# Unread matrix products at 24 places of TensorE's program in a two-layer encoder

### What does this kernel compute?

```python
def trunk(x, mem, ...):
    for l in range(DEPTH):                                   # DEPTH = 2
        x = x + token_mixer(rms_norm(x, g_mix[l]), ...)      # windowed and dilated attention, 8 + 8 heads
        x = x + cross_attention(rms_norm(x, g_cross[l]), mem, ...)   # 4 heads, 256 memory rows
        x = x + conv_ffn(rms_norm(x, g_ffn[l]), ...)         # gate, up, conv of width 3, gelu, down; 2816 wide
    return rms_norm(x, g_final)

def conv_ffn(h, w_gu, conv_w, conv_b, w_down):
    g, u = jnp.split(h @ w_gu, 2, axis=-1)
    gc = gp[:, :-2] * conv_w[0] + gp[:, 1:-1] * conv_w[1] + gp[:, 2:] * conv_w[2] + conv_b
    return (jax.nn.gelu(gc) * u) @ w_down
```

### What does the change do?

Ahead of 24 items of the list a new item `warm` is put. On TensorE it writes a number of 128x128 products into a PSUM bank that the next sum or turn overwrites before anything reads it: 156 products in all. Where the table says `NEXT`, the bank is that of the next dense sum, and TensorE first waits until that bank was taken out. The operands are the identity, and for the first 20 products zeros, which VectorE writes at its start into a tile that otherwise holds unread squares. The wait for the first constants moves from the head of TensorE's program to the first turn, behind those 20 products.

```diff
--- before.py
+++ after.py
@@ -500,6 +500,20 @@
     return ("act", "pool" if kv else "dve")
 
 
+NEXT = None
+WARM = {
+    ("turn", 0, "mix", 0): (20, 3), ("turn", 0, "qk", "A", 0, 1): (6, NEXT),
+    ("turn", 0, "out", 0): (3, NEXT), ("lin", 0, "outa", 0, 0, 0): (3, NEXT), ("turn", 0, "out", 3): (3, NEXT),
+    ("lin", 0, "outa", 0, 0, 3): (3, NEXT), ("lin", 0, "cob", 0, 0, 0): (3, NEXT),
+    ("turn", 1, "qk", "B0", 1, 1): (3, NEXT), ("qkv", 1, "B1", 1, 0, 1): (9, 3), ("turn", 1, "mem", 0, 0): (6, NEXT),
+    ("turn", 1, "mem", 1, 0): (6, NEXT), ("memv", 1, 0, 0): (8, NEXT), ("turn", 1, "probs", "B1", 3): (4, NEXT),
+    ("turn", 1, "heads", "B1", 0): (5, NEXT), ("turn", 1, "out", 4): (14, NEXT), ("score", 1, "X", 0): (8, NEXT),
+    ("value", 1, "X", 2): (4, NEXT), ("lin", 1, "coa", 0, 4, 0): (3, NEXT), ("turn", 1, "ox", 2): (6, NEXT),
+    ("lin", 1, "cob", 0, 4, 0): (3, NEXT), ("gu1", 1, 0, 0, 0): (8, 5), ("turn", 1, "g", 0): (4, 0),
+    ("turn", 1, "g", 1): (6, 0), ("turn", 1, "g", 5): (18, 0),
+}
+
+
 class Plan:
 
 
@@ -530,6 +544,8 @@
         self.items = after["start"][:2]
         ended = told = 0
         for it in items:
+            if it in WARM:
+                self.items.append(("warm", it[1], it))
             self.items.append(it)
             if it[:3] == ("turn", 0, "mix") and it[3] in (1, 3, 5):
 
@@ -549,8 +565,11 @@
         self.dense, self.dense_index, self.part_number = [], {}, {}
         self.ropes, self.values, self.roped, self.valued = 0, 0, {}, {}
         accs = 0
+        self.next_sums = {}
         for it in self.items:
             kind = it[0]
+            if kind == "warm":
+                self.next_sums[it] = len(self.dense)
             if kind == "score":
                 self.unit[it[1:]] = len(self.unit)
             if sums_of(it):
@@ -1091,8 +1110,24 @@
             def turned_done(*turn):
                 pe.wait_ge(lo_done, number[("turn",) + turn])
 
+            def keep_warm(it):
+
+                n, bank = WARM[it[2]]
+                if bank is NEXT:
+                    d = plan.next_sums[it]
+                    pe.wait_ge(*taken_out(plan.dense[d - DENSE_BANKS]))
+                    bank = dense_bank(plan.dense[d])
+                if it[2] == ("turn", 0, "mix", 0):
+
+                    pe.wait_ge(dve_step, 2)
+                src = JUNK[:, 0:P] if it[2] == ("turn", 0, "mix", 0) else EYE[:, :]
+                for _ in range(n):
+                    pe.matmul(PS[:, bank, 0:P], src, src, start=True, stop=True, skip_group_check=True)
+
             def do(it):
                 kind, l = it[0], it[1]
+                if kind == "warm":
+                    keep_warm(it)
                 if kind == "turn":
                     if number[it] > 2:
 
@@ -1344,8 +1379,9 @@
                 if i % group == group - 1:
                     ins.then_inc(valued, 1)
 
-            pe.wait_ge(first_landed, 16)
             for it in plan.items:
+                if it == ("turn", 0, "mix", 0):
+                    pe.wait_ge(first_landed, 16)
                 do(it)
 
 
@@ -1797,6 +1833,7 @@
                 dve.sem_inc(lo_done, 1)
 
             own(nc.vector.memset(ZERO[:, :], 0.0))
+            own(nc.vector.memset(JUNK[:, 0:P], 0.0))
             for it in plan.items:
                 do(it)
 
```

### Where does the old version spend its time?

The page is one execution under the profiler, slowest core; times in us unless marked ns, Lnnn a source line. Parts: engine busy times, 40 slices in busy tenths (PEclk is TensorE's granted clock), DMA queues, the critical chain, the costliest instruction groups (busy, mean ns, idle before and its releaser), DMA issues. The chain is left out here.

```text
span 1092.7 us, 15810 instructions; the slowest of 8 cores (1083.9 to 1092.7 us)
## 1 busy us (share of the span) xinstructions
PE 1012.3 (93%) x5728; PEld 867.8 (79%) x5728; DVE 636.3 (58%) x1205; ACT 498.5 (46%) x937; POOL 324.0 (30%) x170
## 2 busy tenths in 40 slices
PE   5999999898999999999999999999989688789995
PEld 5898999678888788888888888887978587568884
DVE  4457666575546667561256513615545668568995
ACT  4256756566455442322232312225446565456763
POOL 1443123014433235444444444443134011000000
PEclk9999999999999999999999999999989898678887
DMA  7411111212332123332333232322553037458991
GB/s 227 156 59 59 40 40 39 78 39 76 93 103 78 59 77 97 96 99 97 98 93 102 92 104 90 107 89 75 194 157 95 20 101 222 139 169 249 306 312 45
DMA packets 33915, 122.08 MB, mean 112 GB/s; under 512 B 3760, under 2 KB 3888, under 8 KB 33712
## 3 DMA queue, kind: packets, MB, share of 16 engines
q1 hardware_dynamic: 31968, 114.83, 33.7%
q10 hardware_dynamic: 1872, 6.24, 1.8%
HBM read 120.53 MB, written 0.52 MB: 111 GB/s over the span
## 5 line engine op out<-in xcount | busy, mean ns | idle before, releaser
L786 POOL TENSOR_TENSOR w_lo<-w_landed_tile,w_hi 128x1024 fp32r<-128x1024 f32 x113 | 272.8, 2416 | 453.1 <-ACT w_hi L789 426.4
L1032 PE MATMUL ps<-w_hi,x_turned 128*128 128x256 f32 (+1 forms) x1152 | 266.7, 315 | 14.9 <-DVE x_turned L1621 9.3
L1032 PE MATMUL ps<-x_turned,w_hi 128*128 128x512 f32 (+1 forms) x784 | 240.8, 389 | 0.3 <-DVE x_turned L1621 0.3
L789 ACT CAST w_hi<-w_landed_tile 128x1024 fp32r<-128x1024 f32 x140 | 146.2, 1050 | 186.5 <-PE ps L1032 186.3
L1032 PEld LDWEIGHTS ps<-w_hi,x_turned 128*128 128x128 f32 x1152 | 196.7, 197 | 25.4 <-issue 18.1
L1032 PE MATMUL ps<-w_hi,regions 128*128 128x512 f32 (+1 forms) x588 | 187.8, 396 | 2.0 <-DVE regions L1619 2.0
L1032 PE MATMUL ps<-w_lo,x_turned 128*128 128x256 f32 (+1 forms) x576 | 176.8, 307 | 0.0
L1032 PEld LDWEIGHTS ps<-x_turned,w_hi 128*128 128x128 f32 x784 | 146.0, 188 | 29.9 <-DVE x_turned L1621 0.8
L1032 PE MATMUL ps<-x_turned,w_lo 128*128 128x512 f32 (+1 forms) x392 | 152.0, 388 | 0.0
L1032 PEld LDWEIGHTS ps<-w_hi,regions 128*128 128x128 f32 x588 | 114.9, 199 | 24.3 <-issue 2.8
L1032 PEld LDWEIGHTS ps<-w_lo,x_turned 128*128 128x128 f32 x576 | 113.5, 197 | 2.9 <-issue 0.2
(11 more groups left out here) (146 smaller groups left out, 1317.8 us busy)
## 6 DMA issues: line engine op xcount, KB each, us to landing
w_landed_tile<-weights_dram SPq DMA_DIRECT2D x164, 512.0 KB, 3.7
x_residual<-weights_dram SPq DMA_DIRECT2D x52, 512.0 KB, 5.2
masks_conv_pick<-later_dram ACTq DMA_DIRECT2D x1, 1560.0 KB, 6.7
x_residual<-x_in_dram ACTq DMA_DIRECT2D x4, 256.0 KB, 7.6
x_residual<-x_in_dram SPq DMA_DIRECT2D x4, 256.0 KB, 6.6
scratch<-mem_in_dram ACTq DMA_DIRECT2D x2, 512.0 KB, 6.5
attention_out<-mem_in_dram ACTq DMA_DIRECT2D x2, 512.0 KB, 6.0
masks_conv_pick<-masks_own_dram ACTq DMA_DIRECT2D x1, 512.0 KB, 3.6
```

The costliest lines, as they stand in the source:

```text
L786: ins = eng.tensor_tensor(lo, src, hi.bitcast(F32), ALU.subtract)
L789: ins = eng.copy(hi, src) if plan.engines[i][0] == "act" else eng.tensor_copy(hi, src)
L1032: ins = pe.matmul(dst, lhsT, rhs, start=start, stop=stop, skip_group_check=True)
```

### How fast was the old version?

| what | value |
|---|---|
| time, median of 3 runs | 1093.95 us (1092.2 to 1095.48) |
| the profiled execution | 1094.44 us; span of its slowest core (core 7) 1092.7 us |
| spans of cores 0 to 7 | 1088.3, 1091.5, 1089.6, 1089.6, 1090.6, 1083.9, 1092.4, 1092.7 us |
| mean granted TensorE clock, cores 0 to 7 | 0.977, 0.971, 0.974, 0.974, 0.974, 0.982, 0.952, 0.949 |
| busy on core 7 | TensorE 93%, VectorE 58%, ScalarE 46%, GpSimd 30% |

### What happened to the run time?

Run time went down by 1.3%.

With the products the kernel takes 1079.04 us (median of 5) where the kernel before takes 1093.95: a ratio of 0.9865, 95% interval 0.985 to 0.988, that is 14.8 us less (1093.95 x 0.0135). One of the 5 executions (1102.24 us, with cores 0 and 1 at a mean clock of 0.95) was disturbed and is left out of the ratio.

A forecast was written before the change was run, and what follows sets the result against it. The prediction took TensorE's waits and the half-speed work behind them as what the change acts on: 5.7 (cross attention) + 2.5 (end) + 4 (earlier stages) = 12 us off 1094, so 1082 us, between 1073 and 1091.

The forecast's parts named there:

- The main cause: Where TensorE waits a few microseconds for a tile, it then runs at 1.2 GHz instead of 2.4; products keep the clock up.
- Cross attention: At 940 to 960 us, products keep the clock up and every core gains about 5.7 us.
- The end behind the last load: 3.87 us of work at 0.50 would take 2 us at full clock; 2.5 us taken for the whole end.
- The earlier stages: At 20 to 40, 200 to 220, 800 to 820, 860 to 880 us: at most 11.6 us, a third taken, 4 us.
- The loads' stretch: At 980 to 1060 us: no gain, as cores at 0.81 and 1.00 took about the same time.
- The price of a product: One product costs 0.23 us, 156 of them 36 us, nearly all inside waits.
- The zeros of the start: At the kernel's start: they give nothing, as the clock was 1.00 there.
- The other side: A third of the products outlast their waits and the clock still drops: 1102 us; chance of slower 0.06.

### Why was the prediction right, and where its terms were off?

The prediction was 1082 us (1073 to 1091), from 1093.95; measured 1079.04 us, a ratio of 0.9865 (0.985 to 0.988). The direction, the cause and about the size were right; of the terms, one was mis-sized, and two others were off by about 1 us each in opposite directions.

**The main cause.** Before, TensorE waits a few microseconds at each change of stage of the second layer (on core 7 for 3.3 us up to 802 us, 4.5 up to 907 and 4.2 up to 1072) and is granted half its clock (1.2 GHz of 2.4) just when its work is what everything waits for. The unread products keep it busy in the waits, and the clock stays up: the time at 0.50 fell from 51.2 to 13.7 us in the median of the cores. With the 24 places and their waits kept but no product in them the kernel took 1094.97 us, a ratio to before of 0.9993 (0.9983 to 1.0004): without the products nothing is left of the gain.

**Cross attention, said to be worth 5.7 us.** This came from two cores of the kernel before: one kept a clock of 0.91 at 940 to 960 us and ended 5.7 us before one that had 0.71. In the traces 6.7 us were won between 930 and 980 us, and all of it stayed to the end. That the number came within 1 us is partly luck. The 5.7 us are a difference of whole spans: core 3 was already 1.6 us behind core 5 at 940 us (compared instruction by instruction), and the stage itself made 4.0 of it. And core 5 was not at full clock either: with the products it gained 2.3 us there itself, and core 3 gained 5.3. Two cores that run the same program at different clocks are a ready-made experiment, but their difference has to be taken over the stage, and it leaves out what the better core still loses.

**The end behind the last load, taken at 2.5 us.** Measured: 1.4 us. On six of the eight cores the clock fell there all the same, for 3.4 us instead of 6.8; the 18 products left the last 1.98 us of the wait empty. With only the second layer's products the same 18 left 1.6 us empty, no core fell there, and the end gave 2.5 us (16.4 ahead at 1085 us, 13.9 at 1060), the size that was forecast. Why the wait was shorter there stays open. Filling it up isn't free: with 36 products there the next turn started 2.0 us late.

**The earlier stages, taken at 4 us: the step that was mis-sized.** It said that at 20 to 40, 200 to 220, 800 to 820 and 860 to 880 us the missing clock is worth at most 11.6 us, and that a third of it would come. Taken as one sum, 7.2 us had been won by 930 us. The two stretches of the first layer gave 0.3 us in all, less than a third of their 3.6: at 20 to 40 us core 7 had a clock of 0.91 after as before, and of the 1.6 us won by 220 us 1.2 were gone by 250; with only the second layer's places the kernel took 1079.23 us, ratio 0.985 (0.9833 to 0.9868), as with all of them. In the second layer well over half came, not a third: 2.3 us at 790 to 820 of at most 3.4 (0.17 of 20 us), 2.8 at 820 to 890 where at most 4.6 were counted (for 860 to 880), and 1.8 at 890 to 920, a stretch that the sum left out. That more came back than a third fits with TensorE being what is waited for right behind such a wait, so that the missing clock counts where it lies in its work; this reason is argued, not shown. This 3.2 us more, 1.0 more in the cross attention and 1.1 less at the end are the 3 us between forecast and measurement.

**The loads' stretch, said to give nothing.** Right: 13.9 us ahead at 980 us and 13.8 at 1060. Core 7 had 0.81 there before and about 0.98 after, and gained nothing in it; the loads set its length (DMA share 0.93 before).

**The price of a product, 0.23 us.** The records show the same to 0.01 us: 18 products start within 4 us. But the agreement was luck. It was read from two turns of 128x128 that lasted 0.46 us together, which is a different thing: a product of this kind has two records and a turn one, a record's own length includes what overlaps with the next, and core 7 ran at 0.81 when these two did. Nearly all lay inside waits, as said: with twice as many the kernel still ran at a clock of 0.995 or more but took 1087.9 us in its best execution, about 9 us more for about 35 us of products.

**The zeros of the start, said to give nothing because the clock was 1.00.** They gave nothing: 0.0 us ahead at 190 us. The reason was not whole: core 7 had 1.00 in the first 20 us before and 0.91 after, a fall to 0.50 at 12.7 us that wasn't there before and that cost nothing measurable, as the first loads are still what TensorE waits for.

**The other side, 1102 us, if a third of the products outlast their waits.** It didn't come with the change's numbers. With twice as many products this mechanism appears without the clock dropping: 1087.9 to 1091.4 us in the four executions of ten in which every core had a mean clock of 0.992 or more.

### What carries over to other kernels?

Look at the granted clock in short stretches around each change of stage, not at its mean: a mean of 0.97 hid 51 us at half speed, worth 15 us. Where the busiest engine's wait can't be shortened, unread products of operands that are there already can fill it up to just before its end; half the number brought about three quarters of the gain here, twice the number took over half of it back even in its best four executions. Do it only where TensorE is what the next stage waits for: ahead of work bound by loads, and in the first layer here, it was worth nothing.

### What did the runs show of the hardware beyond that?

- A third level of the granted clock, 0.81, held on pairs of cores. Before, cores 6 and 7 had it for 132 and 136 us, and 980 to 1060 us wasn't slower for it: core 7 was 9.3 us behind core 5 (at 1.00) at the start of that stretch and 8.9 at its end; with products only from the second layer's cross attention on, cores 2 and 3 had it for 162 us and ended last, at 1087.3 and 1087.8 us where cores 4 and 5 took 1078.6 and 1079.0. With the change no core of the profiled execution had it. The Trainium skill ("TensorE: Matmul & The Clock Gate", section "Seeing it yourself") puts 13/16 of the clock down to a limit on peak current that takes the whole die. The level agrees (0.8125); in these traces it was two cores of a die of four, and the other two had none of it.
- How often a core falls to 0.50 is not the same from core to core in one execution (34.1 to 58.0 us before), and the spans go with it: 1083.9 us for the core with the least, 1091.5 for the one with the most. The Trainium skill ("TensorE: Matmul & The Clock Gate", section "Terms") gives the cost of throttled time as its length times the share of the clock that is missing: by it, as an estimate, the 37.5 us less at 0.50 that the cores had in the median would give 18.8 us; the traces show 15.2 us, so here it was an upper bound.
- Keeping the clock up at one wait can move a fall to a later one (at 234 to 235 us, on three cores), which gave back 1.2 of 1.6 us in the median.
